# Activation transposes moved from TensorE to VectorE, and the running sums of the adaptive norm kept in PSUM

## The chip, the cores and the metric

The kernel runs on one core of one Trainium2 chip. The metric is the device time of one execution in microseconds (us). Before the change the median of three runs is 3108.34 us (3105.78 to 3109.06).

## What is computed

The program is one launch that takes 256 tokens of 2048 channels through two blocks. Cut to what matters here, the reference is this:

```python
def first_block(x, ...):
    x = x + 0.5 * _swiglu(_rmsnorm(x, ffn1_norm), ffn1_w_gu, ffn1_w_down)
    x = x + _token_mixing(_rmsnorm(x, mix_norm), ...)
    x = x + 0.5 * _swiglu(_rmsnorm(x, ffn2_norm), ffn2_w_gu, ffn2_w_down)

def _swiglu(h, w_gu, w_down):
    gate, up = split(h @ w_gu, 2)          # 2048 -> 2 x 5632
    return (silu(gate) * up) @ w_down      # 5632 -> 2048

def second_block(x, c, ...):               # two layers l
    mod = silu(c) @ w_ada[l] + b_ada[l]    # 2048 -> 3 x 2048, of c alone
    shift, scale, gate = split(mod, 3)
    h = _rmsnorm(x, norm_g[l]) * (1 + scale) + shift
    ...
```

The change touches the two feed-forward blocks (`_swiglu`) and the product `silu(c) @ w_ada[l]`, which needs only `c` and is computed beside them: layer 0's beside the first feed-forward block (f = 0), layer 1's beside the second (f = 1).

## The kernel before

**The stream of slabs.** All weights come as slabs of 512 KB (128 x 1024 float32) in a ring of four stage buffers. SyncE (`load`, L701 to L705) issues the load of slab n once slab n-4 has been split. ScalarE rounds each slab to a high part (`rounded_part`, L1417 to L1419), and GpSimd (`rest`, L789) or VectorE (`slab_lo`, L1853) subtracts it from the slab, which gives the rest. Which of the two engines does it is fixed by the set `by_vector`: in the feed-forward blocks VectorE has the odd slabs. TensorE (`wide_passes`, L903 to L916) multiplies with the high part (8 matmuls, L910) and, once the rest is there, with the rest (4 matmuls, L915).

**A feed-forward block** has 264 slabs. The first 176 are 11 groups of 16: in each group 8 slabs of the gate's columns and 8 of the up columns, for 512 columns at a time. The last 88 slabs are the down product, 4 x 22. Every engine's part is a loop written out by hand over the same slab numbers (`ffn`, `ffn_act`, `ffn_vec`, `load_ffn`), and each engine runs its own instructions strictly in that order.

**The activations of a group.** After the gate's 8 slabs ScalarE writes silu into a buffer in SBUF (`silu`, L1480). When the group's last slab is done VectorE multiplies by the up sums (`gated`, L1899, at slab 3 of the next group). The product has tokens on partitions and must be turned. TensorE does this (`turn_act`, L972, called after slab 2 of the next group): eight 128x128 transposes through the helper at L828 into PSUM banks 6 and 7. ScalarE rounds the result (`round_act`, L1486, at slab 6), VectorE takes the rest (`rest_act`, L1907, at slab 7). The 11 groups of both blocks make 22 such turns. TensorE's turn waits for VectorE's `gated`, and ScalarE's next silu waits for the turn.

**The adaptive norm.** `w_ada` of a layer comes in 96 loads of 512 KB (`load_ada`, L707 to L714) into a ring of two buffers, on the same SyncE queue as the slabs; load m waits until VectorE is done with load m-2. The list `ADA_AT` says at which slab number each load stands, in SyncE's loop as in VectorE's. For each load VectorE does two multiply-adds (`ada`, L1863, L1866, L1869) into a running sum in SBUF. After 8 loads it splits the sum into high part and rest (L1872, L1873), TensorE adds over the partitions with two matmuls into bank 4 (`ada_reduce`, L969, one slab after the last load's number), and VectorE picks the columns (`ada_pick`, L1880 and L1881, two slabs after it). There are 12 such sums per layer.

VectorE already turns blocks of `x` in the first block's down product and in the output product ahead of the second block (`turn_block`, L1787 to L1800), 32x32 blocks at a time, from SBUF to SBUF.

```python
# before, TensorE's loop over the slabs of a group
if side == 0 and q == 2 and j > 0:
    turn_act(f, j - 1)
between(n - s0)          # ada_reduce at ADA_AT[8b+7] + ADA_SUM
```

## Time and profile before

| what | value |
|---|---|
| runs | 3108.34 us median (3105.78 to 3109.06) |
| the profiled execution's own time | 3100.37 us |
| its span, first to last instruction | 3098.2 us |
| granted TensorE clock over the span | 0.997 of 2.4 GHz |
| busy in the span | TensorE 99%, VectorE 65%, ScalarE 47%, GpSimd 41% |

A row gives the engine (PE is TensorE's matmuls, PEld its weight loads, DVE VectorE, ACT ScalarE, POOL GpSimd, SPq the DMA issues of SyncE), the line, the operation, what it writes and reads with shapes, and how often. Matmuls are pipelined, so the mean duration of one (390 ns) is longer than the step from one to the next; a stretch of TensorE is best read from the starts in the timeline. "Idle before" is the engine's idle time just before the instructions and what ended it.

### The profile page before, as it was taken

Reading aid. Unit: us, or ns where it says so; the run is one execution under the profiler, and the core shown is the slowest. Engines: PE = TensorE matmul, PEld = TensorE weight load, DVE = VectorE, ACT = ScalarE, POOL = GpSimd, SP = SyncE. Lnnn points to the kernel's source line nnn. Section 1 sums busy time; section 2 is a strip of 40 time slices with the busy share of each in tenths; the row PEclk is TensorE's granted clock in tenths of the full one; section 3 lists DMA queues with packets and bytes.
Section 4 is the critical chain, followed back from the end, with each engine's and each line's share of the span. In section 5 each row is a group of like instructions: output and inputs, shape, how many; then the busy total and the mean of one; then the engine's idle time right before and its main releaser. Section 6 shows DMA issues by size and latency. Waiting matters only on the chain.

```text
span 3098.2 us, 46475 instructions
## 1 busy us (share of the span) xinstructions
PE 3061.4 (99%) x18990; PEld 2702.4 (87%) x18990; DVE 2008.1 (65%) x2494; ACT 1447.5 (47%) x1877; POOL 1274.0 (41%) x621
## 2 busy tenths in 40 slices
PE   8999999999999999999999999999999999999998
PEld 7888888888999999998888888888899998899986
DVE  5778577784323446777567766667469864589764
ACT  6444444344567555544544434444444454544444
POOL 4444444444566554594444444444610004510013
PEclk9999999999999999999999999999999999999999
DMA  7878778785776555465787878787566545565554
GB/s 239 275 246 278 265 260 273 248 287 178 217 180 182 155 166 150 144 176 198 238 269 255 275 248 282 241 287 253 189 193 189 159 143 197 166 189 179 153 167 167
DMA packets 486653, 662.74 MB, mean 214 GB/s; under 512 B 67992, under 2 KB 273544, under 8 KB 486184
## 3 DMA queue, kind: packets, MB, share of 16 engines
q1 hardware_dynamic: 480952, 655.05, 66.2%
q0 software_dynamic: 4448, 2.94, 0.3%
q8 instruction: 150, 2.46, 0.3%
q10 hardware_dynamic: 1040, 1.78, 0.2%
q14 instruction: 63, 0.52, 0.1%
HBM read 655.47 MB, written 2.10 MB: 212 GB/s over the span
## 4 chain that ended last, share of the span: by engine, by line
PE 95%; DVE 2%; ACT 1%; DMA 1%; issue 1%; POOL 0%; ACTq 0%; SPq 0%; DVEq 0%
PE ps L910 34%; PE ps L838 23%; PE ps L915 17%; PE ps L844 11%; PE ps L828 2%; PE ps L869 1%; PE ps L1364 1%; PE ps L1154 1%; PE ps L1135 1%; DVE h_plain L1798 0%; DVE narrow_split_slabs L1853 0%; PE ps L969 0%; PE ps L1062 0%; PE ps L1162 0%; PE ps L1192 0%
## 5 line engine op out<-in xcount | busy, mean ns | idle before, releaser
L789 POOL TENSOR_TENSOR split_slabs<-stage,split_slabs 128x1024 fp32r<-128x1024 f32 x296 | 753.0, 2544 | 1359.9 <-ACT split_slabs L1419 1359.9
L1419 ACT ACTIVATE split_slabs<-stage 128x1024 fp32r<-128x1024 f32 x592 | 627.1, 1061 | 898.3 <-PE ps L915 652.6
L910 PE MATMUL ps<-split_slabs,h_split 128*128 128x512 f32 x3312 | 827.2, 392 | 0.9 <-ACT split_slabs L1419 0.9
L1419 ACT ACTIVATE narrow_split_slabs<-stage 128x1024 fp32r<-128x1024 f32 (+1 forms) x440 | 460.1, 1051 | 637.8 <-PE ps L844 561.0
L838 PE MATMUL ps<-h_split,narrow_split_slabs 128*128 128x256 f32 x5856 | 745.9, 280 | 0.0
L910 PEld LDWEIGHTS ps<-split_slabs,h_split 128*128 128x128 f32 x3312 | 621.0, 188 | 133.4 <-issue 5.1
L838 PEld LDWEIGHTS ps<-h_split,narrow_split_slabs 128*128 128x128 f32 x5856 | 700.5, 188 | 15.7 <-issue 12.3
L1853 DVE TENSOR_TENSOR split_slabs<-stage,split_slabs 128x1024 fp32r<-128x1024 f32 x296 | 404.6, 1369 | 348.3 <-ACT split_slabs L1419 348.0
L789 POOL TENSOR_TENSOR narrow_split_slabs<-stage,narrow_split_slabs 128x1024 fp32r<-128x1024 f32 (+1 forms) x181 | 436.6, 2421 | 311.5 <-ACT narrow_split_slabs L1419 304.0
L915 PE MATMUL ps<-split_slabs,h_split 128*128 128x512 f32 x1656 | 443.0, 389 | 0.3 <-POOL split_slabs L789 0.3
L1853 DVE TENSOR_TENSOR narrow_split_slabs<-stage,narrow_split_slabs 128x1024 fp32r<-128x1024 f32 x259 | 334.8, 1295 | 153.7 <-ACT narrow_split_slabs L1419 152.2
L844 PE MATMUL ps<-h_split,narrow_split_slabs 128*128 128x256 f32 x2928 | 396.5, 278 | 1.6 <-POOL narrow_split_slabs L789 1.3
L915 PEld LDWEIGHTS ps<-split_slabs,h_split 128*128 128x128 f32 x1656 | 311.0, 188 | 65.8 <-POOL split_slabs L789 0.7
L844 PEld LDWEIGHTS ps<-h_split,narrow_split_slabs 128*128 128x128 f32 x2928 | 362.9, 188 | 2.6 <-POOL narrow_split_slabs L789 1.9
L910 PE MATMUL ps<-split_slabs,act_split 128*128 128x512 f32 x1392 | 344.3, 389 | 0.0
L910 PEld LDWEIGHTS ps<-split_slabs,act_split 128*128 128x128 f32 x1392 | 261.1, 188 | 54.4
L1866 DVE SCALAR_TENSOR_TENSOR U<-U,cact 128x512 f32<-128x512 f32 x168 | 215.1, 1281 | 7.3 <-DMA U<-in_w_ada 6.7
L1869 DVE SCALAR_TENSOR_TENSOR U<-U,cact 128x512 f32<-128x512 f32 x192 | 211.8, 1103 | 6.8
L915 PE MATMUL ps<-split_slabs,act_split 128*128 128x512 f32 x696 | 186.3, 389 | 1.1 <-DVE split_slabs L1853 1.1
L915 PEld LDWEIGHTS ps<-split_slabs,act_split 128*128 128x128 f32 x696 | 130.5, 188 | 29.1 <-DVE split_slabs L1853 2.0
L1880 DVE TENSOR_TENSOR ps<-ps,base_consts 128x512 f32<-128x512 f32 x24 | 16.8, 700 | 147.8 <-PE ps L969 147.8
L2220 DVE SCALAR_TENSOR_TENSOR U<-U,params 128x256 f32<-128x256 f32 x240 | 112.2, 509 | 0.0
(253 smaller groups left out, 2163.4 us busy)
## 6 DMA issues: line engine op xcount, KB each, us to landing
stage<-in_w_in SPq DMA_DIRECT2D x360, 512.0 KB, 3.7
stage<-in_ffn_w_gu SPq DMA_DIRECT2D x352, 512.0 KB, 4.9
U<-in_w_ada SPq DMA_DIRECT2D x192, 512.0 KB, 5.6
stage<-in_ffn_w_down SPq DMA_DIRECT2D x176, 512.0 KB, 5.4
stage<-in_w_out SPq DMA_DIRECT2D x96, 512.0 KB, 4.2
stage<-in_w_in SPq DMA_DIRECT2D x80, 128.0 KB, 2.8
stage<-in_w_branch_c SPq DMA_DIRECT2D x32, 192.0 KB, 3.3
stage<-in_cmp_w SPq DMA_DIRECT2D x8, 512.0 KB, 5.5
```

The source lines that it names most:

```text
L789: nc.gpsimd.tensor_tensor(slab_part(n, 1, size(n)), stage[:, n % RING, 0:size(n)], slab_part(n, 0, size(n)).bitcast(F32), ALU.subtract).th ...
L828: return nc.tensor.transpose(dst, src, ident[0:n, 0:n])
L838: mm(bank[:, c * S:(c + 1) * S], w[0][:, kk, at:at + P], moving(kk, i), start=first and c == 0 and kk == 0 and i == 0, stop=False)
L844: ins = mm(bank[:, c * S:(c + 1) * S], w[1][:, kk, at:at + P], moving(kk, 0), start=False, stop=last and c == outs - 1 and kk == chunks - 1)
L869: ins = mm(acc(g)[:, c * S:(c + 1) * S], w[:, kk, c * P:(c + 1) * P], hx[:, i, KC * k + kk, :], start=first and c == 0 and kk == 0, stop=l ...
L910: mm(ps[:, 2 * pair + T, :], stationary(kk, i)[:, T * P:(T + 1) * P], w[0][:, kk, :], start=first and kk == 0 and i == 0, stop=False)
L915: ins = mm(ps[:, 2 * pair + T, :], stationary(kk, 0)[:, T * P:(T + 1) * P], w[1][:, kk, :], start=False, stop=last and kk == WK - 1)
L1419: return fn(slab_part(n, 0, size(n)), stage[:, n % RING, 0:size(n)], ACT.Copy)
L1853: v.tensor_tensor(slab_part(n, 1), stage[:, n % RING, :], slab_part(n, 0).bitcast(F32), ALU.subtract).then_inc(lo_vec, 1)
L1866: ins = v.scalar_tensor_tensor(total, w[:, 0, :], cact[:, 2 * k:2 * k + 1], total, ALU.mult, ALU.add)
L1869: v.scalar_tensor_tensor(total, w[:, 1, :], cact[:, 2 * k + 1:2 * k + 2], total, ALU.mult, ALU.add).then_inc(ada_load, 1)
L2220: ins = v.scalar_tensor_tensor(cy[:, c, :], src, col, cy[:, c, :], ALU.mult, ALU.add)
```

## The change

TensorE's transposes of the activations go. VectorE turns them instead: 16 transposes of 32 partitions x 256 elements for each group, four at each of slabs 4 to 7, straight into PSUM banks 6 and 7. ScalarE's rounding and VectorE's rest of the turned product move from slabs 6 and 7 to slabs 10 and 11. Slab 5 of each group after the first (and of the down product) goes from VectorE to GpSimd. The running sum of the adaptive norm lies in PSUM bank 5, TensorE's sum stands two slabs after the last load instead of one, and the pick seven instead of two. The loads of `w_ada` are spread anew: 64 of 96 among the slabs whose number in their group is not 3 to 8, then 32 at every second slab of the down product. ScalarE's squares write their unused result into bank 7 where bank 5 is now taken.

```diff
-ADA_SUM, ADA_PICK = 1, 2
-ADA_AT = [18 + m * 230 // ADA_LOADS for m in range(ADA_LOADS)]
+ADA_SUM, ADA_PICK = 2, 7
+ADA_EARLY = 64
+def ada_places():
+    free = [i for i in range(25, GU_SLABS) if i % 16 not in range(3, 9)]
+    early = [free[m * len(free) // ADA_EARLY] for m in range(ADA_EARLY)]
+    late = ADA_LOADS - ADA_EARLY
+    return early + [GU_SLABS + 9 + m * (DOWN * DOWN_GROUPS - 24) // late for m in range(late)]
+ADA_AT = ada_places()
...
+        by_vector -= {s + 16 * j + 5 for s in (S_F1, S_F2) for j in range(1, GU_GROUPS + 1)}
...
-            def turn_act(f, j):                      # TensorE
-                pe.wait_ge(evacuated, (G_F1, G_F2)[f] + j + 1)
...
-                for c in range(4):
-                    for T in range(TT):
-                        last = transpose(ps[:, 6 + c // 2, ...], u(SILU, P, TT, WN)[:, T, c * P:(c + 1) * P])
-                last.then_inc(act_turned, 1)
...
-                            if side == 0 and q == 2 and j > 0:
-                                turn_act(f, j - 1)
-                        if d == 0 and q == 2:
-                            turn_act(f, GU_GROUPS - 1)
...
-                    fn(ps[:, 5, :], x[:, T, b * WN:(b + 1) * WN], ACT.Square, ...
+                    fn(ps[:, 7 if r in (1, 3) and b < 3 else 5, :], x[:, T, b * WN:(b + 1) * WN], ACT.Square, ...
...
-                        if j > 0 and q == 6:         # ScalarE (and i == 6 in the down product)
+                        if j > 0 and q == 10:
                             round_act(f, j - 1)
...
-                    dve.wait_ge(ada_red, ADA_GROUPS * f + b)
-                w, total = u(ADA_RING, P, 2, WK, WN)[:, m % 2], u(ADA_ACC + WN, P, WN)
+                    dve.wait_ge(ada_split_done, ADA_GROUPS * f + b)
+                w, total = u(ADA_RING, P, 2, WK, WN)[:, m % 2], ps[:, 5, :]
...
                 if k == 7:
+                    if ADA_GROUPS * f + b >= 1:
+                        dve.wait_ge(ada_red, ADA_GROUPS * f + b)
...
+                def turn_act(j, a):                  # VectorE
+                    rows = slice(a * SQUARE, (a + 1) * SQUARE)
+                    src = u(SILU, P, TT, WN).rearrange("p t (c w) -> p t c w", c=4)
+                    dst = ps[:, 6:8, :].rearrange("p k (c t s) -> p t (k c) s", c=2, t=TT)
+                    if a == 0:
+                        dve.wait_ge(evacuated, g0 + j + 1)
+                    for b in range(P // SQUARE):
+                        turned_rows = slice(b * SQUARE, (b + 1) * SQUARE)
+                        last = v.transpose(dst[turned_rows, :, :, rows], src[rows, :, :, turned_rows])
+                    if a == P // SQUARE - 1:
+                        last.then_inc(act_turned, 1)
...
-                        if j > 0 and q == 7:         # VectorE (and i == 7 in the down product)
+                        if j > 0 and 4 <= q < 8:
+                            turn_act(j - 1, q - 4)
+                        if j > 0 and q == 11:
                             rest_act(j - 1)
```

## Rows read from the trace of the kernel before

**Rows 1.** The page's first part, busy time of each engine.

```profile
PE 3061.4 (99%) x18990; PEld 2702.4 (87%) x18990; DVE 2008.1 (65%) x2494; ACT 1447.5 (47%) x1877; POOL 1274.0 (41%) x621
```

**Rows 2.** The chain that ended last, by engine.

```profile
PE 95%; DVE 2%; ACT 1%; DMA 1%; issue 1%; POOL 0%; ACTq 0%; SPq 0%; DVEq 0%
```

**Rows 3.** All waits of the run: us in total, times, longest.

```profile
ACT split_slabs L1419 <- PE ps L915: 652.6, 414, 4.3
...
DVE ps L1880 <- PE ps L969: 147.8, 24, 8.6
...
SPq L714 <- DVE U L1869: 94.5, 65, 6.1
```

**Rows 4.** Timeline of TensorE, first block: start, us, line, count.

```profile
106.04 1.98 PE L910 MATMUL ps<-split_slabs,h_split 128*128 128x512 f32 x8
...
111.48 1.98 PE L910 MATMUL ps<-split_slabs,h_split 128*128 128x512 f32 x8
113.29 1.07 PE L915 MATMUL ps<-split_slabs,h_split 128*128 128x512 f32 x4
114.20 1.03 PE L828 MATMUL ps<-base_consts,U 128*128 128x128 f32 x8
114.99 2.09 PE L910 MATMUL ps<-split_slabs,h_split 128*128 128x512 f32 x8
116.92 1.07 PE L915 MATMUL ps<-split_slabs,h_split 128*128 128x512 f32 x4
```

**Rows 5.** The same timeline at the first block's seventh turn.

```profile
337.96 1.07 PE L915 MATMUL ps<-split_slabs,h_split 128*128 128x512 f32 x4
339.16 1.09 PE L828 MATMUL ps<-base_consts,U 128*128 128x128 f32 x8
340.01 2.09 PE L910 MATMUL ps<-split_slabs,h_split 128*128 128x512 f32 x8
```

**Rows 6.** The same timeline in the first block's down product.

```profile
590.59 1.98 PE L910 MATMUL ps<-split_slabs,act_split 128*128 128x512 f32 x8
593.39 1.20 PE L915 MATMUL ps<-split_slabs,act_split 128*128 128x512 f32 x4 [0.82 <-DVE split_slabs L1853]
594.42 1.99 PE L910 MATMUL ps<-split_slabs,act_split 128*128 128x512 f32 x8
```

**Rows 7.** Groups of VectorE's instructions, first block (60 to 752 us): busy, mean ns, idle.

```profile
L1853 DVE TENSOR_TENSOR split_slabs<-stage,split_slabs 128x1024 fp32r<-128x1024 f32 x124 | 171.9, 1388 | 99.4 <-ACT split_slabs L1419 99.1
L1866 DVE SCALAR_TENSOR_TENSOR U<-U,cact 128x512 f32<-128x512 f32 x84 | 111.0, 1321 | 2.6 <-DMA U<-in_w_ada 2.1
L1869 DVE SCALAR_TENSOR_TENSOR U<-U,cact 128x512 f32<-128x512 f32 x96 | 109.0, 1135 | 3.4
...
L1899 DVE SCALAR_TENSOR_TENSOR U<-ps,rstd,U 128x512 f32<-128x512 f32 x22 | 15.4, 743 | 3.0 <-PE ps L915 2.9
L1907 DVE TENSOR_TENSOR act_split<-ps,act_split 128x512 fp32r<-128x512 f32 x22 | 14.1, 682 | 0.0
...
L1880 DVE TENSOR_TENSOR ps<-ps,base_consts 128x512 f32<-128x512 f32 x12 | 8.4, 700 | 65.9 <-PE ps L969 65.9
```

**Rows 8.** VectorE's transposes of x: duration ns min/median/max.

```profile
L1798 DVE STREAM_TRANSPOSE h_plain<-x_res x96: 424/436/442, 581.6 to 1467.5; 32x256 f32<-32x256 f32 x96
```

**Rows 9.** Timeline of VectorE around the turn of rows 4.

```profile
110.34 3.30 DVE L1853 TENSOR_TENSOR split_slabs<-stage,split_slabs 128x1024 fp32r<-128x1024 f32 x1
...
119.83 1.22 DVE L1853 TENSOR_TENSOR split_slabs<-stage,split_slabs 128x1024 fp32r<-128x1024 f32 x1
```

**Rows 10.** Stretches: us, then busy of PE, PEld, DVE, ACT, POOL; PEclk, DMA, GB/s.

```profile
60.00:70.00 10.00, 10.00 (x47) 8.25 (x46) 9.96 (x7) 3.40 (x4) 7.03 (x3) 1.00 0.93 314
...
110.00:300.00 190.00, 190.00 (x859) 157.60 (x858) 147.23 (x140) 80.54 (x86) 87.92 (x34) 1.00 0.78 261
```

**Rows 11.** The page's DMA issues: KB each, median us to landing.

```profile
U<-in_w_ada SPq DMA_DIRECT2D x192, 512.0 KB, 5.6
```

**Rows 12.** The page's groups: GpSimd's rests of the wide slabs.

```profile
L789 POOL TENSOR_TENSOR split_slabs<-stage,split_slabs 128x1024 fp32r<-128x1024 f32 x296 | 753.0, 2544 | 1359.9 <-ACT split_slabs L1419 1359.9
```

More of the change, by code:

```diff
@@ L970, in ada_reduce @@
                 last.then_inc(ada_red, 1)
-            def turn_act(f, j):
-                at = GU_GROUPS * f + j
-                pe.wait_ge(evacuated, (G_F1, G_F2)[f] + j + 1)
-                if at == 0:
-                    pe.wait_ge(*vec_out.after("par", len(PARAM_TILES) - 1))
-                if at > 0:
-                    pe.wait_ge(act_lo, at)
-                for c in range(4):
-                    for T in range(TT):
-                        last = transpose(ps[:, 6 + c // 2, (c % 2) * S + T * P:(c % 2) * S + (T + 1) * P],
-                                         u(SILU, P, TT, WN)[:, T, c * P:(c + 1) * P])
-                last.then_inc(act_turned, 1)
             def ffn(f, s0, g0, r):
@@ L1444, in squares @@
                         act.wait_ge(*squared.after(square_n[0] - 1))
-                    fn(ps[:, 5, :], x[:, T, b * WN:(b + 1) * WN], ACT.Square, accum_out=ssq[:, r % 2, T, b:b + 1]
+                    fn(ps[:, 7 if r in (1, 3) and b < 3 else 5, :], x[:, T, b * WN:(b + 1) * WN], ACT.Square, accum_out=ssq[:, r % 2, T, b:b + 1]
                        ).then_inc(*squared.mark(square_n[0]))
@@ L1520, in ffn_act @@
                     round_upto(s0 + GU_SLABS + i)
-                    if i == 6:
+                    if i == 10:
                         round_act(f, GU_GROUPS - 1)
@@ L1951, in ffn_vec @@
                     between(GU_SLABS + i)
-                    if i == 7:
+                    if 4 <= i < 8:
+                        turn_act(GU_GROUPS - 1, i - 4)
+                    if i == 11:
                         rest_act(GU_GROUPS - 1)
```

## Prediction

> **What bounds the kernel now.** I read the busy times first: TensorE is busy 99% of the span, VectorE 65%, GpSimd 41% [rows 1]. A pipelined engine can look busy without being the limit, so the chain comes next: TensorE is 95% of it, VectorE 2% [rows 2]. Then the waits, for who is ahead of whom: ScalarE's rounding waits 652.6 us for TensorE to give slots back [rows 3]. The weights are ready early, and TensorE sets the pace. So I read the change from TensorE's own timeline. A slab there is 1.81 us with the high part and 0.91 us with the rest: the starts 111.48, 113.29 and 114.20 [rows 4]. That is 2.72 us, so 16 slabs of a group take 43.5 us. Between two slabs stand eight transposes, and nothing runs on TensorE meanwhile. What is taken out there comes off the end, as long as no other engine becomes late.
>
> **What TensorE loses.** The eight transposes take 114.99 - 114.20 = 0.79 us, and the slab behind them runs 116.92 - 114.99 = 1.93 us instead of 1.81 to its rest [rows 4]. One turn costs 0.79 + 0.12 = 0.91 us; all 22 look alike in the timeline: 22 x 0.91 = 20.0 us.
>
> In front of two of the turns, one in each block, TensorE also waits for VectorE's product: 337.96 to 339.16 is 1.20 us instead of 0.91, and the transposes take 0.85 instead of 0.79 [rows 5]. The wait goes with the turn, since TensorE next needs that product five slabs later: 2 x (0.29 + 0.06) = 0.7 us.
>
> In the first block's down product TensorE twice waits for a rest from VectorE. Once the step is 2.80 us instead of 1.81, and the next one 1.03 instead of 0.91 [rows 6]; that is 1.1 us, and the second place costs 0.6 us by the same reading, together 1.7. These go if VectorE is earlier there, and stay if not. I take half, 0.8, between the ends 0 and 1.7.
>
> The 48 matmuls that add over the partitions stay and cost what they did. The new place of ScalarE's squares changes a bank, not a length: nothing.
>
> **What VectorE gains and loses, first block.** TensorE's saving stands only under this cover. The transposes are 11 x 16 = 176 instructions. Those of x, of the same shape, take 0.424 to 0.442 us [rows 8]: 176 x 0.436 = 77 us. No row shows one that writes PSUM. The nearest instruction that reads and writes PSUM takes 0.70 us for 512 elements a partition, twice as many [rows 7]; so the bounds are 0.42 and 0.70 us. I take 0.44, the same instruction with the same blocks. By either bound it lies beside TensorE's work.
>
> The multiply-adds of the running sum now take one operand from PSUM. They average 1.32 and 1.13 us today, while a product with one operand in PSUM takes 0.68 or 0.74 [rows 7]; the long ones today run beside a rest on GpSimd, the PSUM ones show no such stretching. With 0.70 for each of the 180: 111.0 + 109.0 - 180 x 0.70 = 94 us less; the bounds are 0 and 97 (at 0.68). The start of each sum and its split should shrink likewise; I leave them out. Slab 5's rest leaves VectorE: 11 x 1.39 = 15 us less [rows 7]. And the pick waits 65.9 us in this block for TensorE's sum [rows 7]. Five slabs behind it, 13.6 us, VectorE, which can be at most four slabs ahead through the ring, should find it done.
>
> So VectorE does 77 - 94 - 15 = 32 us less and loses 66 us of waiting. It has 147 of 190 us busy in the thick of the block [rows 10]: the cover holds on the average.
>
> **The queues.** The first transpose waits for a product that VectorE itself finished a slab before. Behind the sixteen stand slab 7's rest and those that follow, and ScalarE waits for the last one at its slab 10 with the rounding of slab 11 and the next silu behind it. Take rows 9's group with TensorE's new pace: it starts at 106.04, and slab 7's rest is wanted at 106.04 + 7 x 2.72 + 1.81 = 126.9 [rows 4]. VectorE is through with slab 3's rest at 110.34 + 3.30 = 113.6, a bad case, for another takes 1.22 [rows 9]. It has 12 transposes and a rest of 1.2 us to do: 12 x 0.44 + 1.2 ends at 120.1, so 6.8 us to spare; a transpose could take (126.9 - 1.2 - 113.6)/12 = 1.0 us before TensorE waits. GpSimd gets slab 5 between 4 and 6: three rests of 2.54 [rows 12] for three slabs of 2.72, and on the whole 11 x 2.54 = 28 us in a block, where it is busy 88 of 190 [rows 10].
>
> SyncE's queue is the tight place. The number of loads is the same, but among ten free slabs (27.2 us) now stand 6.6 loads of w_ada, one in 4.1 us, instead of one in 230/96 x 2.72 = 6.5. A load waits for the last but one: two loads need a landing of 5.6 us [rows 11] and two multiply-adds of 1.4, so one in 3.5 us can go. It fits, with little over, and behind a blocked load of w_ada queue the slabs. The bytes: 16.6 x 0.524 MB in 27.2 us is 320 GB/s; the most that I saw is 314 at a DMA share of 0.93 [rows 10]. The six slabs without loads let it catch up. In the down product it is one load in 5.4 us, 289 GB/s.
>
> By the Trainium skill (VectorE: DVE Perf Modes, "The three transpose paths" and "Rules for kernel authors") the move is the wrong way round: VectorE transposes only 32x32 blocks and into SBUF, and a 128x128 transpose whose result may lie in PSUM belongs on TensorE. The rows bear its count out, 16 x 0.44 = 7.0 us on VectorE against 0.79 on TensorE; if engine time were what counts, the sum by the rule would be 22 x (7.0 - 0.9) = 134 us lost, against 20 us won on the engine that sets the end.
>
> **The sum.** 20.0 + 0.7 + 0.8 = 21.5 us. The profiled execution's own 3100.4 us (span 3098.2 and 2.2 around it) becomes 3078.9. The median of the runs stands 7.9 above it; the saving is TensorE's time at a clock that stays at 1.00, its 2.4 GHz level [rows 10], so I take the same off the median: 3108.3 - 21.5 = 3086.8 us.
>
> **The rivals.**
>
> A. The w_ada ring throttles the slabs. For it: the little room worked out above, and SyncE's 94.5 us of waits for the multiply-adds already [rows 3]. Against it: TensorE hardly waits, although VectorE was held up to 8.6 us at once by a pick [rows 3]. If rests of 3.3 us [rows 9] stand in front, two loads need 7.0 + 2.1 us, one in 4.55; 6.6 x 0.45 = 3.0 us late at the end of each dense stretch. If only 2.4 us are covered, TensorE pays 0.6 us in each of 18 stretches, 11 us: 3098.
>
> B, slower than before. A transpose into PSUM is far dearer than one into SBUF, and VectorE's late rest of slab 7 stops TensorE in every group. It costs from 1.0 us on, and loses all and 0.2% more when 12 x (t - 1.0) = 27.7/22 = 1.26 us, so at t = 1.1 us, 2.5 times rows 8. At t = 1.2: 22 x 12 x 0.2 = 53 us, 3140. For it: no row shows this write. Against: 0.70 us for twice the elements with both sides in PSUM [rows 7]. The rule of the Trainium skill above points this way too, since its table has that transpose going to SBUF alone.
>
> C. The gain isn't there: TensorE only waited in another place during the turns, and the next slab isn't ready 0.91 us earlier. 3108. Against it: ScalarE waits for TensorE, not the other way [rows 3].
>
> **How the numbers follow.** Forecast 0.80, A 0.10, B 0.05, C 0.05. The likeliest case alone reaches from 3108.3 - (20.0 + 0.7 + 1.7) less the 3.3 us by which the runs spread, 3082.6, to about 3092 with a part of A. With A the range is 3082 to 3098. A difference of 0.2%, 6.2 us, is about what a measurement can tell from no change. Faster by more than that: the forecast and nearly all of A, 0.89. Within it: C and A's end, 0.06. Slower: B, 0.05.
>
> **What would show it.** Right: 176 transposes fewer at TensorE's helper line, starts of consecutive slabs 2.72 us apart through a group but for the sums; 352 more transposes on VectorE near 0.44 us, multiply-adds near 0.70, picks with next to no wait. For A: steps over 2.72 us in slabs 9 to 16 with VectorE waiting for w_ada or ScalarE for stage loads. For B: transposes over 1 us and TensorE waiting for a rest at slab 7. Wrong altogether: slabs still 3.6 us apart after slab 2.

## The result and the profile after

The changed kernel takes 3082.4 us (median of four runs, 3079.19 to 3084.55). The kernel before took 3107.06 us on the same chip; the ratio is 0.9919, with a 95% interval of 0.9902 to 0.9936. That is 25 us less, where 21.5 was forecast. The sign and the mechanism are as predicted; the time lies at the very low end of the range of 3082 to 3098, and 0.9919 x 3107.06 = 3081.9 is just below it.

The profiled execution of the changed kernel took 3084.55 us, with a span of 3082.7 us. First the page's busy times and the chain by engine, the answer to [rows 1] and [rows 2]:

```profile
PE 3047.6 (99%) x18814; PEld 2691.3 (87%) x18814; DVE 1930.9 (63%) x2824; ACT 1446.8 (47%) x1877; POOL 1291.7 (42%) x643
...
PE 97%; DVE 1%; ACT 1%; issue 0%; DMA 0%; POOL 0%; ACTq 0%; DVEq 0%
```

TensorE has 176 matmuls less, the 22 x 8 transposes, and VectorE 330 instructions more but less busy time. The chain has nearly nothing left but TensorE.

The timeline of TensorE at the first turn, the place of [rows 4] (start, us, engine, line, count). L921 is the high part, L926 the rest:

```profile
110.42 1.98 PE L921 MATMUL ps<-split_slabs,h_split 128*128 128x512 f32 x8
112.23 1.07 PE L926 MATMUL ps<-split_slabs,h_split 128*128 128x512 f32 x4
113.14 1.98 PE L921 MATMUL ps<-split_slabs,h_split 128*128 128x512 f32 x8
114.95 1.07 PE L926 MATMUL ps<-split_slabs,h_split 128*128 128x512 f32 x4
115.86 1.98 PE L921 MATMUL ps<-split_slabs,h_split 128*128 128x512 f32 x8
```

Nothing stands between two slabs any more: 110.42, 113.14 and 115.86 are 2.72 us apart. Apart from the sums of the adaptive norm the slabs of both feed-forward blocks look like this once the first one has started up; from 60 us to its end the trace lists no wait of TensorE. Next all waits of the run, as in [rows 3] (us in total, times, longest):

```profile
ACT split_slabs L1412 <- PE ps L926: 844.7, 540, 2.6
...
SPq L725 <- DVE ps L1862: 258.5, 148, 4.5
```

ScalarE now waits longer for TensorE, 844.7 us against 652.6: the weights are even earlier. SyncE stands 258.5 us instead of 94.5 in front of `w_ada` loads, as rival A feared, but no wait of TensorE comes of it. VectorE's groups in the first block (60 to 740 us), with the columns of [rows 7]:

```profile
L1846 DVE TENSOR_TENSOR split_slabs<-stage,split_slabs 128x1024 fp32r<-128x1024 f32 x113 | 143.1, 1266 | 186.1 <-ACT split_slabs L1412 185.4
L1908 DVE STREAM_TRANSPOSE ps<-U 32x256 f32<-32x256 f32 x176 | 80.1, 455 | 2.5
L1862 DVE SCALAR_TENSOR_TENSOR ps<-U,cact,ps 128x512 f32<-128x512 f32 x96 | 72.6, 756 | 3.4
L1859 DVE SCALAR_TENSOR_TENSOR ps<-U,cact,ps 128x512 f32<-128x512 f32 x84 | 63.1, 751 | 10.0 <-DMA U<-in_w_ada 8.6
...
L1875 DVE TENSOR_TENSOR ps<-ps,base_consts 128x512 f32<-128x512 f32 x12 | 8.4, 696 | 0.1
```

A transpose into PSUM takes 455 ns. The multiply-adds fall from 1.32 and 1.13 us to 0.75. The pick waits 0.1 us instead of 65.9. VectorE's time in front of ScalarE's rounding, which is its spare time, goes from 99.1 us to 185.4.

Where the 25 us come from is read from TensorE's timeline, cut at the last matmul of each stage. Two traces of each kernel (the second of each is from the repeated runs below) give these lengths in us:

| stage | before | before, second | after | after, second |
|---|---|---|---|---|
| first feed-forward block, with what stands ahead of it | 754.30 | 758.64 | 742.09 | 741.83 |
| token mixing | 721.00 | 722.59 | 723.12 | 722.62 |
| second feed-forward block | 735.44 | 735.40 | 725.06 | 725.06 |
| layer 0 | 436.59 | 440.66 | 441.77 | 441.83 |
| layer 1 | 438.98 | 439.67 | 438.76 | 438.68 |

The two feed-forward blocks gain 12.2 and 10.4 us in the first pair of traces, 16.8 and 10.3 in the second: together 22.6 and 27.1. The stages that the change doesn't touch move by several us from trace to trace of one and the same kernel; the last section comes back to that.

### The profile page after: what moved, and what is told of

Same layout as the page of the kernel before. It is cut to its first block, busy times and chain, and to the rows that moved or that the text cites. A ratio compares the mean times of both kernels' runs of the same rounds, so it can differ in the third digit from the quotient of the medians.

```text
span 3082.7 us, 46476 instructions
## 1 busy us (share of the span) xinstructions
PE 3047.6 (99%) x18814; PEld 2691.3 (87%) x18814; DVE 1930.9 (63%) x2824; ACT 1446.8 (47%) x1877; POOL 1291.7 (42%) x643
## 4 chain that ended last, share of the span: by engine, by line
PE 97%; DVE 1%; ACT 1%; issue 0%; DMA 0%; POOL 0%; ACTq 0%; DVEq 0%
PE ps L921 36%; PE ps L849 23%; PE ps L926 18%; PE ps L855 12%; PE ps L839 1%; PE ps L880 1%; PE ps L1357 1%; PE ps L1147 1%; PE ps L1128 1%; DVE narrow_split_slabs L1846 0%; PE ps L980 0%; PE ps L1055 0%; PE ps L1185 0%; PE ps L1155 0%; PE ps L1177 0%
## 5 line engine op out<-in xcount | busy, mean ns | idle before, releaser
L800 POOL TENSOR_TENSOR split_slabs<-stage,split_slabs 128x1024 fp32r<-128x1024 f32 x318 | 772.9, 2432 | 1320.6 <-ACT split_slabs L1412 1320.5
L1412 ACT ACTIVATE split_slabs<-stage 128x1024 fp32r<-128x1024 f32 x592 | 626.7, 1060 | 878.5 <-PE ps L926 844.7
L921 PE MATMUL ps<-split_slabs,h_split 128*128 128x512 f32 x3312 | 824.6, 391 | 0.9 <-ACT split_slabs L1412 0.9
L921 PEld LDWEIGHTS ps<-split_slabs,h_split 128*128 128x128 f32 x3312 | 622.4, 188 | 134.3 <-issue 5.1
L1846 DVE TENSOR_TENSOR split_slabs<-stage,split_slabs 128x1024 fp32r<-128x1024 f32 x274 | 349.5, 1276 | 527.3 <-ACT split_slabs L1412 526.0
L926 PE MATMUL ps<-split_slabs,h_split 128*128 128x512 f32 x1656 | 442.9, 389 | 0.3 <-POOL split_slabs L800 0.3
L926 PEld LDWEIGHTS ps<-split_slabs,h_split 128*128 128x128 f32 x1656 | 310.8, 188 | 65.7 <-POOL split_slabs L800 0.7
L921 PE MATMUL ps<-split_slabs,act_split 128*128 128x512 f32 x1392 | 344.1, 389 | 0.0
L921 PEld LDWEIGHTS ps<-split_slabs,act_split 128*128 128x128 f32 x1392 | 261.3, 188 | 54.6
L926 PE MATMUL ps<-split_slabs,act_split 128*128 128x512 f32 x696 | 186.1, 389 | 0.0
L1908 DVE STREAM_TRANSPOSE ps<-U 32x256 f32<-32x256 f32 x352 | 160.3, 455 | 5.0
L926 PEld LDWEIGHTS ps<-split_slabs,act_split 128*128 128x128 f32 x696 | 130.7, 188 | 27.3
L1862 DVE SCALAR_TENSOR_TENSOR ps<-U,cact,ps 128x512 f32<-128x512 f32 x192 | 145.1, 756 | 6.8
L1859 DVE SCALAR_TENSOR_TENSOR ps<-U,cact,ps 128x512 f32<-128x512 f32 x168 | 126.2, 751 | 19.0 <-DMA U<-in_w_ada 16.2
```

The costliest lines, as they stand in the source:

```text
L800: nc.gpsimd.tensor_tensor(slab_part(n, 1, size(n)), stage[:, n % RING, 0:size(n)], slab_part(n, 0, size(n)).bitcast(F32), ALU.subtract).th ...
L921: mm(ps[:, 2 * pair + T, :], stationary(kk, i)[:, T * P:(T + 1) * P], w[0][:, kk, :], start=first and kk == 0 and i == 0, stop=False)
L926: ins = mm(ps[:, 2 * pair + T, :], stationary(kk, 0)[:, T * P:(T + 1) * P], w[1][:, kk, :], start=False, stop=last and kk == WK - 1)
L1412: return fn(slab_part(n, 0, size(n)), stage[:, n % RING, 0:size(n)], ACT.Copy)
L1846: v.tensor_tensor(slab_part(n, 1), stage[:, n % RING, :], slab_part(n, 0).bitcast(F32), ALU.subtract).then_inc(lo_vec, 1)
L1859: ins = v.scalar_tensor_tensor(total, w[:, 0, :], cact[:, 2 * k:2 * k + 1], total, ALU.mult, ALU.add)
```

## The experiments

Two theories stood against each other. **Theory 1**: TensorE's turns are what is saved, and the adaptive part, by freeing VectorE of waits and of long instructions, is the cover without which the saving is lost. **The rival**: some other part gains (the new places of the loads, slab 5 on GpSimd), or the transposes alone would do. In the recorded expectations the rival has several forms: 2 (something else than the turns and the waits gains), 3 (the transposes alone suffice) and 4 (one part of the adaptive cover decides). All twelve runs, each beside the kernel before on the same chip:

| run | what it is | median us | ratio to before, interval |
|---|---|---|---|
| after_again | the changed kernel | 3083.75 | 0.9930, 0.9918 to 0.9941 |
| before_again | the kernel before | 3108.13 | 1.0002, 0.9991 to 1.0012 |
| only_turn | transposes on VectorE alone | 3112.88 | 1.0020, 1.0007 to 1.0033 |
| only_ada | adaptive part alone | 3105.21 | 0.9991, 0.9981 to 1.0001 |
| slab5_vector | after, slab 5 on VectorE | 3083.20 | 0.9928, 0.9914 to 0.9943 |
| old_places | after, loads spread evenly | 3084.61 | 0.9931, 0.9916 to 0.9946 |
| two_parts | after, both of these undone | 3082.44 | 0.9923, 0.9908 to 0.9938 |
| pick3 | after, pick one slab behind the sum | 3094.31 | 0.9962, 0.9948 to 0.9977 |
| start_waits | after, a sum starts behind TensorE's last | 3124.24 | 1.0057, 1.0042 to 1.0073 |
| sum_sbuf | the same, and the sum in SBUF | 3149.01 | 1.0148, 1.0123 to 1.0172 |
| turn_x2 | after, each transpose twice | 3117.61 | 1.0040, 1.0025 to 1.0055 |
| turn_x3 | after, each transpose three times | 3273.77 | 1.0539, 1.0515 to 1.0563 |

"Late" below is TensorE's lost time in the two feed-forward blocks: what a slab's part takes in the timeline over 1.81 us (high) or 0.91 us (rest), where it is over by more than 0.25 us, from 60 us on, so without the start-up that every kernel here has.

### The two kernels again

No edit in either.

> The changed kernel once more, unedited. Theory 1: the change saves what TensorE's timeline shows in the two feed-forward blocks, 22.5 us (20.0 for the turns, 0.7 for the waits in front of two of them, 1.7 for the two late rests), and nothing else; the measured 24.7 us differs from it only by how long the other stages happened to take. Ratio 0.9927 to 0.9928; in its profile both blocks as long as in the first profile (to 0.2 us), the other stages different by some us. Rival 2: the change also shortens the stages behind the blocks by 2 to 3 us in every run; ratio 0.9915 to 0.9920.

> The kernel before once more, unedited. Theory 1: ratio 1.000; in its profile the two feed-forward blocks are as long as in the first profile (to 0.3 us), but the stages between and behind them are several us longer or shorter, because there TensorE takes some slabs at 2.72 us and others at 2.83 us at full clock, and how many of each differs from run to run; the run at 3108 would be one with more slabs at 2.83 than the profiled one at 3100. Rival 2: the stages outside are the same to 1 us in both profiles of this kernel, so the 7 us by which they are longer in the changed kernel's profile belong to the change.

The two times came out as expected; the saving is 0.0070 x 3107.0 = 22 us here, by the interval 18 to 25. The kernel before missed one expectation: its first block was to be as long as in the first trace to 0.3 us, and it is 4.3 us longer (758.64 against 754.30). Rival 2, a gain behind the blocks, isn't in the table above: no other stage of the changed kernel is shorter by more than 1 us in both pairs. The second trace of the kernel before is worth more than its time. This is TensorE in its first down product, at a place where the first trace shows no delay:

```profile
652.41 1.98 PE L910 MATMUL ps<-split_slabs,act_split 128*128 128x512 f32 x8
657.29 2.08 PE L915 MATMUL ps<-split_slabs,act_split 128*128 128x512 f32 x4 [2.91 <-DVE split_slabs L1853]
```

From 652.41 to 657.29 are 4.88 us instead of 1.81: VectorE's rest was 3.07 us late. Together with three smaller delays (0.68, 0.44 and 0.96) the late rests of the first block lose 5.2 us here; in the first trace, [rows 6], they lost 1.4 by the same measure, 1.7 as the prediction read it with what follows. In neither trace of the changed kernel is there any.

### The transposes alone

The adaptive part is left as it was: the sum in SBUF, the old places, the pick one slab behind TensorE's sum, ScalarE's squares in bank 5; slab 5 stays on VectorE.

```diff
-ADA_SUM, ADA_PICK = 2, 7
+ADA_SUM, ADA_PICK = 1, 2
-ADA_AT = ada_places()
+ADA_AT = [18 + m * 230 // ADA_LOADS for m in range(ADA_LOADS)]
...
-        by_vector -= {s + 16 * j + 5 for s in (S_F1, S_F2) for j in range(1, GU_GROUPS + 1)}
...
-                    dve.wait_ge(ada_split_done, ADA_GROUPS * f + b)
-                w, total = u(ADA_RING, P, 2, WK, WN)[:, m % 2], ps[:, 5, :]
+                    dve.wait_ge(ada_red, ADA_GROUPS * f + b)
+                w, total = u(ADA_RING, P, 2, WK, WN)[:, m % 2], u(ADA_ACC + WN, P, WN)
...
-                    if ADA_GROUPS * f + b >= 1:
-                        dve.wait_ge(ada_red, ADA_GROUPS * f + b)
```

> Only the transposes moved to VectorE (rounding and rest at slabs 10 and 11); the running sum in SBUF, the old places of the loads, the pick two slabs behind and slab 5 on VectorE as before. Theory 1: without the lighter sums and the later picks VectorE is late behind its transposes. In a group it has, besides 7 us of transposes, about three loads of w_ada at 2.4 us, slab 5's rest, and where a pick falls into slabs 3 to 8 up to 8 us of waiting; its rest of slab 7 then comes 2 to 8 us late in the groups with a pick. TensorE waits 10 to 30 us in all: 3090 to 3115. Rival 3: VectorE has room enough anyway, and the transposes alone bring 20 to 22 us: 3085 to 3088.

Measured: 3112.88 us, 1.0007 to 1.0033 times the kernel before and so a little slower, as theory 1 expected. TensorE's weight loads, TensorE and VectorE wait for these (us, times, longest; L925 is the rest's matmul in this kernel, L1872 the pick):

```profile
PEld ps L925 <- DVE split_slabs L1845: 27.4, 27, 3.1
...
PE ps L925 <- DVE split_slabs L1845: 16.9, 17, 2.7
...
DVE ps L1872 <- PE ps L979: 66.4, 22, 8.2
```

TensorE's 20 us are saved and lost again: VectorE's rests come too late in 25 places, 25.4 us in all. The transposes by themselves bring no gain.

### The adaptive part alone

TensorE keeps its transposes at the old place, everything of the adaptive norm is as in the changed kernel; slab 5 stays on VectorE. The edit against the changed kernel, in its main lines (the turn after the last group goes the same way):

```diff
-        by_vector -= {s + 16 * j + 5 for s in (S_F1, S_F2) for j in range(1, GU_GROUPS + 1)}
...
+                            if side == 0 and q == 2 and j > 0:
+                                turn_act(f, j - 1)
...
-                        if j > 0 and q == 10:
+                        if j > 0 and q == 6:
                             round_act(f, j - 1)
...
-                        if j > 0 and 4 <= q < 8:
-                            turn_act(j - 1, q - 4)
-                        if j > 0 and q == 11:
+                        if j > 0 and q == 7:
                             rest_act(j - 1)
```

> Only the adaptive norm's part: sum in PSUM, new places, sum and pick at 2 and 7; the transposes on TensorE and slab 5 on VectorE as before. Theory 1: it saves only waits of TensorE, the two late products (0.7 us) and the two late rests (1.7 us): 2 us less than before, ratio 0.9993, the 22 turns still at 0.91 us each. Rival 2: the lighter sums save more than that by themselves; 5 us or more less than before.

Measured: 3105.21 us, 0.9981 to 1.0001, as theory 1 expected. The late rests of the first block are gone (TensorE is late 0 us; the block takes 751.3 us, 3.0 less than in the first trace of before) and nothing else is gained, since the turns are still on TensorE. VectorE's spare time in front of ScalarE's rounding is 262.3 us in the first block here; this is what the transposes are paid from. From this kernel to the changed one only the transposes' move and slab 5 are left, and the two blocks shorten by 19.2 us (751.3 + 735.0 against 742.1 + 725.1), where the prediction had 20.0 for the turns.

### Slab 5, the places of the loads, and both

```diff
-        by_vector -= {s + 16 * j + 5 for s in (S_F1, S_F2) for j in range(1, GU_GROUPS + 1)}
```

> The changed kernel with slab 5's rest back on VectorE. Theory 1 (VectorE has some 6.8 us to spare in front of slab 7's rest, and only all the old burdens together overrun it): 1.3 us more there, TensorE waits 0 to 2 us in all, ratio 0.993. Rival 4 (one part of the cover decides): 15 us or more come back, ratio 0.998.

```diff
-ADA_AT = ada_places()
+ADA_AT = [18 + m * 230 // ADA_LOADS for m in range(ADA_LOADS)]
```

> The changed kernel with the loads of w_ada at their old places, evenly over the slabs, also beside the transposes. Theory 1: about two and a half loads at 1.5 us more in slabs 3 to 8, 3.8 us of the 6.8 to spare; TensorE waits under 8 us in all, ratio 0.993 to 0.9955. Rival 4: 15 us or more come back, ratio 0.998. Rival A (the dense stretches throttle the ring): VectorE's waits for w_ada and SyncE's for VectorE shrink and the time gets shorter than that of the changed kernel.

Both undone in one kernel:

> The changed kernel without its two smaller edits: slab 5's rest is VectorE's again in each group, and the loads of the adaptive weights are spread evenly again; the transposes on VectorE, the sum in PSUM and the pick five slabs behind stay. Theory 1 (these two edits do not carry the gain, not even together): TensorE late under 1 us in both blocks, 3081 to 3087. Rival (each alone was covered by the other: together they make VectorE late at slab 7): TensorE late 5 us or more, 3089 to 3105.

3083.20, 3084.61 and 3082.44 us: by their ratios within about 0.1% of each other and of the changed kernel, and TensorE late 0 us in all three traces. All three came out as theory 1 expected. These two edits bring nothing that can be measured here, and the simpler kernel without them is as fast. The first group of VectorE in the first block of the kernel without either (the line is L1845 there) shows why:

```profile
L1845 DVE TENSOR_TENSOR split_slabs<-stage,split_slabs 128x1024 fp32r<-128x1024 f32 x124 | 156.4, 1261 | 177.2 <-ACT split_slabs L1411 176.6
```

Eleven more rests cost 13.3 us of VectorE's time (143.1 becomes 156.4), and 176.6 us of spare time are left. Not undone by themselves were the later places of ScalarE's rounding and VectorE's rest of the turned product, which came with the transposes in every run, and TensorE's sum one slab later.

### The pick's place

```diff
-ADA_SUM, ADA_PICK = 2, 7
+ADA_SUM, ADA_PICK = 2, 3
```

> The changed kernel with the pick one slab behind TensorE's sum instead of five. Theory 1: VectorE's waits for the sum come back, 4 to 8 us each and over 100 us in both blocks, but only one pick of twelve falls into slabs 3 to 8, so TensorE waits under 8 us in all; ratio 0.993 to 0.9955. Rival 4: the late pick is what makes room; 15 us or more come back, ratio 0.998.

Measured: 3094.31 us, by the ratios about 10 above the changed kernel and a little above what theory 1 expected (0.993 to 0.9955). Some waits of the run:

```profile
DVE ps L1875 <- PE ps L980: 153.8, 24, 9.1
...
PEld ps L926 <- DVE split_slabs L1846: 8.3, 7, 3.0
```

VectorE stands up to 9.1 us in front of a pick, with the rests behind it in its queue, and TensorE is late 8.7 us in eight places of the first block; that block takes 751.8 us instead of 742.1. The four slabs of distance between this place and the changed kernel's are worth some 10 us, all of it in the first block: the second takes 725.3 us against 725.1, though VectorE waits there as often.

### The sum's place, and the wait in front of its start

First the sum back in SBUF, in the place that the split's rest also uses. So its start must wait until TensorE has added up the group before:

```diff
-                    dve.wait_ge(ada_split_done, ADA_GROUPS * f + b)
-                w, total = u(ADA_RING, P, 2, WK, WN)[:, m % 2], ps[:, 5, :]
+                    dve.wait_ge(ada_red, ADA_GROUPS * f + b)
+                w, total = u(ADA_RING, P, 2, WK, WN)[:, m % 2], u(ADA_ACC + WN, P, WN)
...
-                    if ADA_GROUPS * f + b >= 1:
-                        dve.wait_ge(ada_red, ADA_GROUPS * f + b)
```

> The changed kernel with the running sum back in SBUF, in the place where the split's rest goes too, so that each sum's start waits for TensorE's last sum as before. Theory 1: the multiply-adds average 1.1 to 1.3 us again and GpSimd's rests 2.55, VectorE has 90 us less room in a block but none of it in slabs 3 to 8; TensorE waits under 8 us, ratio 0.993 to 0.9955. Rival 4: the sum in PSUM is the cover; 15 us or more come back, ratio 0.998.

Measured: 3149.01 us, 1.0123 to 1.0172. Theory 1 had given this less than 8 us and was wrong: it is the dearest of all the parts undone, 62.8 us by the two blocks' lengths. Rival 4 had expected about the time of the kernel before and fell short too. The edit changes two things at once, the operand's place and the wait, so the second kernel puts back the wait alone:

```diff
-                    dve.wait_ge(ada_split_done, ADA_GROUPS * f + b)
+                    dve.wait_ge(ada_red, ADA_GROUPS * f + b)
```

> The changed kernel with one wait put back: a new running sum starts only after TensorE's sum of the group before (the sums stay in PSUM, so no operand goes back to SBUF). Theory 1 (what cost 66 us when the sum lay in SBUF with this wait was above all the wait: VectorE stands up to 10 us in front of a start with rests of slabs queued behind it, and slack elsewhere cannot be carried past the few slabs that the ring holds): waits of VectorE at the first multiply of 80 to 140 us in the two blocks, TensorE late 15 to 45 us in all, 3098 to 3128. Rival (it was the place: two operands in SBUF beside GpSimd's rests, multiply-adds of 1.1 instead of 0.75 us): the same waits but TensorE late under 5 us, 3082 to 3089.

Measured: 3124.24 us; the blocks take 766.9 and 736.3 us, 24.8 and 11.2 more than after, TensorE late 31.6 us. Both are within theory 1's ranges and far from the rival's; VectorE's waits at the start, 152.7 us in the two blocks, are a little above the 140 expected. The groups of VectorE in the first block, first with the sum in SBUF, then with the wait alone:

```profile
L1862 DVE SCALAR_TENSOR_TENSOR U<-U,cact 128x512 f32<-128x512 f32 x96 | 104.7, 1091 | 3.4
L1859 DVE SCALAR_TENSOR_TENSOR U<-U,cact 128x512 f32<-128x512 f32 x84 | 92.5, 1101 | 13.7 <-DMA U<-in_w_ada 13.0
...
L1856 DVE TENSOR_SCALAR U<-U,cact 128x512 f32<-128x512 f32 x12 | 7.8, 651 | 64.7 <-PE ps L980 64.7
```

```profile
L1862 DVE SCALAR_TENSOR_TENSOR ps<-U,cact,ps 128x512 f32<-128x512 f32 x96 | 72.5, 756 | 3.4
L1859 DVE SCALAR_TENSOR_TENSOR ps<-U,cact,ps 128x512 f32<-128x512 f32 x84 | 63.0, 750 | 17.6 <-DMA U<-in_w_ada 16.6
...
L1856 DVE TENSOR_SCALAR ps<-U,cact 128x512 f32<-128x512 f32 x12 | 9.0, 753 | 73.0 <-PE ps L980 73.0
```

The waits at the start are alike, 64.7 and 73.0 us, and they cost 36.0 us. The operand's place is the difference between the two kernels and costs the other 26.8: above all multiply-adds of 1.1 us instead of 0.75, 61.7 us more of VectorE's time in the first block. So a sum in PSUM gives two things here: shorter instructions, and a buffer of its own that TensorE doesn't hold. The place was tried only on top of the wait; no run has the sum in SBUF without it, so what the place costs by itself stays open.

### How dear a transpose may be

Each transpose is issued twice, or three times, one behind the other's end.

```diff
+                        for again in range(2 - 1):        # range(3 - 1) for three
+                            chained(v.transpose(dst[turned_rows, :, :, rows], src[rows, :, :, turned_rows]), 'again', f, j, a, b, again)
                         last = v.transpose(dst[turned_rows, :, :, rows], src[rows, :, :, turned_rows])
```

> The changed kernel with each of VectorE's transposes issued twice, the second behind the first's end, so one transpose costs about 2 x 0.455 plus a hand-over, 0.95 to 1.05 us. Theory 1 (the prediction's limit: TensorE waits only once a transpose costs over 1.0 us): TensorE late 0 to 15 us in the two blocks, 3082 to 3098; VectorE's waits for ScalarE's rounded slabs fall from some 185 us in the first block to about 100. Rival (VectorE has no room to spare already: any further 7 us a group go on the path): 22 x 7.3 = 160 us, about 3240.

> The changed kernel with each of VectorE's transposes issued three times, about 1.45 us for one. Theory 1 (the limit of 1.0 us lies in each group, at slab 7's rest): 22 x 12 x 0.45 = 119 us lost, 3200, with TensorE waiting for a rest in nearly each group; from 3150 to 3260. Rival (only VectorE's idle time in the whole block counts, 185 us in the first against 2 x 80 us added): late under 20 us, 3082 to 3105.

Twice: 3117.61 us; the blocks take 27.7 us more than after, TensorE late in 15 places. More than the 0 to 15 us expected of theory 1, far from the rival's 160. VectorE's time in front of ScalarE's rounding falls to 74.4 us in the first block, not to about 100. Three times: 3273.77 us, 190.9 us more in the two blocks and late in 88 places, among them slab 7's rest behind each of the 22 turns; above the range too, and far from its rival, which counted VectorE's spare time over the whole block. So the limit that the prediction worked out, 1.0 us for a transpose, is of the right kind and too high. Twice 0.456 us and a hand-over of 0.035 is 0.95 us, and TensorE already waits, five times at slab 7, the place of the prediction, and four times at slab 3, ahead of the group's own transposes; the other six follow right behind these. This is the largest single delay with two transposes, at a slab 3, in TensorE's timeline and then in VectorE's and GpSimd's (start, duration):

```profile
203.83 1.98 PE L921 MATMUL ps<-split_slabs,h_split 128*128 128x512 f32 x8
210.16 2.08 PE L926 MATMUL ps<-split_slabs,h_split 128*128 128x512 f32 x4 [4.36 <-DVE split_slabs L1846]
...
198.02 2.38 DVE L2005 TENSOR_SCALAR U<-U 128x32 f32<-128x32 f32 x1
200.44 0.19 DVE L2004 TENSOR_TENSOR U<-U 128x32 f32<-128x32 f32 x1
200.66 2.32 DVE L2005 TENSOR_SCALAR U<-U 128x32 f32<-128x32 f32 x1
203.02 2.33 DVE L2004 TENSOR_TENSOR U<-U 128x32 f32<-128x32 f32 x1
...
208.26 1.85 DVE L1846 TENSOR_TENSOR split_slabs<-stage,split_slabs 128x1024 fp32r<-128x1024 f32 x1
...
197.96 2.40 POOL L800 TENSOR_TENSOR split_slabs<-stage,split_slabs 128x1024 fp32r<-128x1024 f32 x1 [4.42 <-ACT split_slabs L1412]
200.55 4.75 POOL L800 TENSOR_TENSOR split_slabs<-stage,split_slabs 128x1024 fp32r<-128x1024 f32 x2 [0.19 <-ACT split_slabs L1412]
```

Three tiny instructions of another part of the work hold VectorE for 2.3 us each; the one at 200.44, between two of GpSimd's rests, takes 0.19. Each long one starts within 0.12 us after one of GpSimd's rests has started and ends 0.04 or 0.05 us after its end: 200.40 against 200.36, 202.99 against 202.95, 205.35 against 205.30. With the pick and the product behind them VectorE reaches the rest that TensorE wants only at 208.26. The prediction's bad case was one rest of 3.30 us; here 7.3 us stand in front. The changed kernel has the same tiny instructions, two of them 2.3 or 2.4 us long, and TensorE doesn't wait there.

## Where the prediction was right, and the term that failed

**TensorE's turns: right.** 20.0 + 0.7 us were the sum's first terms. The second block, where no rest came late in either trace, gives them purely: 735.44 - 725.06 = 10.4 us, and half of 20.7 is 10.35. That they come off the end is right too, as the step of 2.72 us through every group shows.

**The late rests: the term that failed.** The prediction took half of 1.7 us, "between the ends 0 and 1.7". All of it went, and 1.7 is what one execution happened to have: the second trace of the same kernel loses 5.2 us there. So the first pair of traces gives 20.0 + 0.7 + 1.7 = 22.4 against 22.6 read from the blocks, the second 20.0 + 0.7 + 5.2 = 25.9 against 27.1. The term that was mis-sized is this one, 0.8 instead of 1.7 to 5.2: it was read from one trace as if its upper end were known, although it differs from one execution to the next. The adaptive part alone removes it, as only_ada shows, without a transpose being moved. What it is worth in the median run isn't shown: only_ada, which removes it and the 0.7 us of the late products, ends 2.8 us below the kernel before by its ratio, with an interval from -0.3 to 5.9. And of the 25 us a part may be the spread of the runs, for the same kernel saved 22 us when it ran again.

**The range.** Its low end was made of those terms, with the late rests at 1.7, and 3.3 us of spread. With 5.2 it would have been 3.5 us lower, and the result would have stood inside. The other two numbers in it were small samples as well: the 3108.3 us it started from was the median of three runs, 3107.06 with a fourth, and the 3.3 us were the spread of those three, where the twelve runs of before_again lie between 3099.58 and 3115.6. Against shifts of that size, being 0.1 us outside says little, and being 0.1 us inside would have been luck.

**VectorE's account: right in sum, off in its parts.** Of the first block's 32 us less, 77 were the transposes (80.1 measured), -94 the multiply-adds (72.6 + 63.1 - 220.0 = -84.3), -15 the eleven rests (143.1 - 171.9 = -28.8, since the others became shorter too). The total is -33.0. The 0.70 us taken for a multiply-add was from the wrong row; its own undisturbed time was in the trace of before, as the shortest and median of its durations show, first before, then after (ns, minimum/median/maximum):

```profile
L1869 DVE SCALAR_TENSOR_TENSOR U<-U,cact x192: 750/752/2996, 64.9 to 2153.7; 128x512 f32<-128x512 f32 x192
```

```profile
L1862 DVE SCALAR_TENSOR_TENSOR ps<-U,cact,ps x192: 754/756/757, 81.2 to 2138.6; 128x512 f32<-128x512 f32 x192
```

The usual instruction doesn't become faster in PSUM, 752 against 756 ns. The long ones go: up to 2996 ns before, 757 at most after. The Trainium skill (SBUF — State Buffer, "Who interferes with whom") says that a VectorE instruction with at most one input from SBUF, outside the modes that use both port pairs, doesn't contend with GpSimd, while one with two inputs there contends with a GpSimd instruction that reads SBUF, since its second input comes through a shared read interface. These two rows agree, and so does the run with the sum back in SBUF, where the mean is 1.09 us again. The held TENSOR_SCALAR rows of the doubled transposes read one tile only; whether they run in such a mode no trace here shows.

**The cover: right that it is needed, and understated.** The prediction said that the saving "stands only under this cover". The transposes alone end slower than before, at 3112.88. But it named the picks and the shorter multiply-adds as about 66 and 94 us of VectorE's time, and did not see the third piece: that a new sum no longer waits for TensorE. Put back into the changed kernel, that wait alone costs 36.0 us, more than the whole gain.

**Slab 5 and the places of the loads: right that nothing is lost, but nothing is won.** Undoing both changes no measurable time. The first was counted as 15 us of VectorE's time, which is spare time of an engine that isn't late; the second as a risk.

**Rival A: refuted.** SyncE's wait did grow, from 94.5 to 258.5 us, but VectorE waited for `w_ada` only 8.6 us in the first block and TensorE not at all; with the old places the time is the same. Nor did the loads reach the rate that was feared, 320 GB/s: from 60 to 70 us it is 262 against 314 before, from 110 to 300 us 269 against 261, and the first four dense stretches of ten slabs (from 85.94, 129.46, 173.48 and 217.51 us) moved 250 to 282. The columns are those of [rows 10]:

```profile
60.00:70.00 10.00, 10.00 (x46) 8.29 (x45) 9.69 (x14) 3.37 (x5) 7.71 (x4) 1.00 0.79 262
...
110.00:300.00 190.00, 190.00 (x839) 157.16 (x838) 140.62 (x208) 81.68 (x85) 96.72 (x40) 1.00 0.81 269
```

**Rival B: its condition didn't come, its mechanism is real.** A transpose into PSUM takes 0.455 us, not 1.1. The doubled and tripled transposes show the loss it described, but beginning earlier: at 0.95 us the whole gain is already lost (1.0025 to 1.0055), where the prediction had the loss begin at 1.0 and eat all at 1.1. By the rule of the Trainium skill weighed in the prediction (VectorE: DVE Perf Modes, "Rules for kernel authors") a 128x128 transpose goes to TensorE if its result may lie in PSUM. The engine time is on the rule's side, 22 x 16 x 0.455 = 160 us on VectorE against 22 x 0.79 = 17 us on TensorE, and the kernel is faster for breaking it, as long as VectorE has that time where it is asked for. That VectorE's transpose goes to SBUF alone, as the prediction took from the table there, isn't so here: 352 of them wrote PSUM.

**Rival C: refuted** by the step of 2.72 us.

## What to carry to other kernels

Work that moves from the engine that sets the end to one with spare time saves only if the second engine has that time at each place: here the same transposes gain 25 us or lose 6, depending on whether VectorE also stands in waits for the first engine and in long instructions. So before moving work, remove what the receiving engine waits for (distance between a result and its reader, a buffer of its own) and count its longest chain between two deadlines, not its mean load. And read a small delay from two executions before it becomes a term: the late rests here were 1.4 us in one and 5.2 in the next.

## What was unexpected

**A long wait costs more than itself.** In the run with three transposes TensorE waits 7.34 us for a rest. TensorE's timeline there, and the stretches (us, busy of PE, PEld, DVE, ACT, POOL, then granted clock, DMA share, GB/s):

```profile
130.44 1.98 PE L921 MATMUL ps<-split_slabs,h_split 128*128 128x512 f32 x8
139.76 2.08 PE L926 MATMUL ps<-split_slabs,h_split 128*128 128x512 f32 x4 [7.34 <-DVE split_slabs L1846]
141.63 2.61 PE L921 MATMUL ps<-split_slabs,h_split 128*128 128x512 f32 x8
144.08 1.07 PE L926 MATMUL ps<-split_slabs,h_split 128*128 128x512 f32 x4
...
130.00:138.00 8.00, 2.42 (x11) 1.68 (x9) 7.52 (x17) 1.06 (x1) 2.74 (x2) 0.88 0.02 6
138.00:140.00 2.00, 0.24 (x1) 0.24 (x2) 1.95 (x3) 0.00 (x0) 0.00 (x0) 0.50 0.00 0
140.00:142.00 2.00, 2.00 (x5) 1.58 (x6) 1.88 (x5) 0.00 (x0) 0.00 (x0) 0.50 0.55 124
```

The granted clock falls to 0.50, the 1.2 GHz level, during the wait, from 1.00 ahead of it, and the first work after it runs there: the rest takes 141.63 - 139.76 = 1.87 us instead of 0.91 and the next high part 144.08 - 141.63 = 2.45 instead of 1.81. So 1.6 us come on top of the wait. The delay of 3.07 us in the second trace of the kernel before has the same tail: the granted clock is 0.50 from 658 to 660 us, and the rest behind the wait takes 0.96 us longer. That is a part of why the late rests were worth more there.

**Two paces at full clock.** In the stages with narrow matmuls (token mixing and the two layers), which no kernel here changes, TensorE takes a slab at one of two steps and keeps to one for long. The same place in layer 0, first in the first trace of the kernel before, then in its second:

```profile
2301.04 1.98 PE L838 MATMUL ps<-h_split,narrow_split_slabs 128*128 128x256 f32 x16
2302.86 1.07 PE L844 MATMUL ps<-h_split,narrow_split_slabs 128*128 128x256 f32 x8
2303.76 1.98 PE L838 MATMUL ps<-h_split,narrow_split_slabs 128*128 128x256 f32 x16
```

```profile
2301.17 2.05 PE L838 MATMUL ps<-h_split,narrow_split_slabs 128*128 128x256 f32 x16
2303.05 1.11 PE L844 MATMUL ps<-h_split,narrow_split_slabs 128*128 128x256 f32 x8
2303.99 2.05 PE L838 MATMUL ps<-h_split,narrow_split_slabs 128*128 128x256 f32 x16
```

Sixteen matmuls take 1.82 us in one and 1.88 in the other, a slab 2.72 or 2.82, with the granted clock at 1.00 in both stretches and no wait in either. Of 100 such slabs of layer 0, 59 take the shorter time for the sixteen in the first trace and 31 the longer, in the second 22 and 67. The first 36 slabs make most of the difference, all at the shorter step in one and all at the longer in the other; the layer takes 436.6 or 440.7 us. Layer 1 flips in the same way, with 437.8 us in the run with three transposes and 441.95 in the one with two. So a pair of single traces can hide or add several us beside what an edit does: in the first pair, layer 0 alone takes back 5.2 of the 22.6 us. What chooses the step is open; no run here was made to find out.
